# Modulation weights by feature: slices and latent job of group 0 made piece by piece

### What is the reference?

```python
c_act = jax.nn.silu(c)
x = layer_norm(x, ln_in_g, ln_in_b)                    # (1, 2048, 1024)
mod = c_act @ w_ada[l] + b_ada[l]                      # 1024 -> 6 * 1024
shift1, scale1, gate1, shift2, scale2, gate2 = [m[:, None, :] for m in jnp.split(mod, 6, axis=-1)]
h = x * (1.0 + scale1) + shift1
proj = h @ w_in[l]
sb_q, sb_k, sb_v, c_q, c_kv, k_rope = jnp.split(proj, split_at, axis=-1)
kv = rms_norm(c_kv, kv_norm_g[l]) @ w_ukv[l]           # latents c_kv: 256 columns, k_rope: 32
...                                                    # two kinds of attention, output projection,
...                                                    # LayerNorm, squared-ReLU MLP, LayerNorm
```

### Which lines change?

The host lays the first two modulations' weights out by feature: piece j (1 MB) holds, for the 128 features of slice j, all eight rows of each partition, for shift and scale. In `phase_begin` piece j is summed (five rows on VectorE, three directly on TensorE), shift and scale of slice j are taken, x of the slice is turned, h made and split, and TensorE runs the latent matmuls of the slice two pieces behind. The latent weights are loaded ahead of the pieces. Two key weight pieces are split at the end of the phase. `phase_keys` begins without the turns, slices and latent matmuls of group 0, splits weight pieces 2 and 3 beside the latent jobs' evacuation, and on ScalarE the later pieces stand at other places. Tiles that both phases use move to the outer scope.

```diff
-                sp.dma_start(A["x"][:, t, :], T["x"][t * P:(t + 1) * P, :]).then_inc(x_loaded[t], 16)
-            for n in range(SLOTS):
-                m, k = n // 4, n % 4 * 2
-                rows = T["w_ada"].rearrange("(p k) n -> p k n", k=KD)[:, k:k + 2, m * D:(m + 1) * D]
-                sp.dma_start(raw[:, n, :, :], rows).then_inc(raw_loaded[n], 16)
+                sp.dma_start(x[:, t, :], T["x"][t * P:(t + 1) * P, :]).then_inc(x_loaded[t], 16)
             for m in range(2):
                 sp.dma_start(lat_raw[:, lat_rows(m), :], T["w_lat"].rearrange("(k p) n -> p k n", p=P)[:, lat_rows(m), :]).then_inc(lat_loaded[m], 16)
-
-            for i, loaded in enumerate(A["raw_loaded"]):
-                sp.dma_start(A["raw"][:, i, :].rearrange("p (k n) -> p k n", k=KD), key_columns(T, i)).then_inc(loaded, 16)
+            for j in range(KD):
+                sp.dma_start(ada[:, j, :, :, :].rearrange("p r m f -> p (r m f)"), T["ada_first"][j]).then_inc(ada_loaded[j], 16)
+            for i, loaded in enumerate(raw_loaded):
+                sp.dma_start(weight_raw(i), key_columns(T, i)).then_inc(loaded, 16)
...
+            def weight_high(i):
+                act.wait_ge(raw_loaded[i], 16)
+                nc.scalar.activation(A["wk_h"][:, :, i * P:(i + 1) * P], weight_raw(i), ACT.Copy).then_inc(w_high, 1)
+
+            for k in range(KD):
+                act.wait_ge(turn_read, k + 1)
+                nc.scalar.activation(h_h[:, k, :], h_f[:, k % F_RING, :], ACT.Copy).then_inc(turn_high, 1)
+                if k >= KD - 2:
+                    weight_high(k - KD + 2)
...
-            pool.wait_ge(lat_high, 1)
-            nc.gpsimd.tensor_tensor(A["wl_l"][:, lat_rows(0), :], lat_raw[:, lat_rows(0), :], A["wl_h"][:, lat_rows(0), :].bitcast(F32), ALU.subtract).then_inc(lat_low, 1)
+            for m in range(2):
+                pool.wait_ge(lat_high, m + 1)
+                nc.gpsimd.tensor_tensor(A["wl_l"][:, lat_rows(m), :], lat_raw[:, lat_rows(m), :], A["wl_h"][:, lat_rows(m), :].bitcast(F32), ALU.subtract).then_inc(lat_low, 1)
+            for k in range(KD):
+                pool.wait_ge(turn_high, k + 1)
+                nc.gpsimd.tensor_tensor(h_l[:, k, :], h_f[:, k % F_RING, :], h_h[:, k, :].bitcast(F32), ALU.subtract).then_inc(turn_low, 1)
...
+            def sum_rows(j):
+                dve.wait_ge(ada_loaded[j], 16)
+                to = partial[:, j % 2, :, :]
+                own.step(nc.vector.tensor_scalar(to, ada[:, j, 0, :, :], c_act[:, 0:1], None, ALU.mult))
+                for r in range(1, SUMMED):
+                    step = nc.vector.scalar_tensor_tensor(out=to, in0=ada[:, j, r, :, :], scalar=c_act[:, r:r + 1], in1=to, op0=ALU.mult, op1=ALU.add)
+                    if r + 1 < SUMMED:
+                        own.step(step)
+                step.then_inc(partial_made, 1)
+
+            def modulation(j):
+                dve.wait_ge(mod_summed, j + 1)
+                shift_sum, scale_sum = sums[j % 2][:, j:j + 1], sums[j % 2][:, KD + j:KD + j + 1]
+                nc.vector.tensor_scalar(R["g1"][:, j:j + 1], scale_sum, cols[:, LNG_AT + j:LNG_AT + j + 1], gain0[:, j:j + 1], ALU.mult, ALU.add)
+                own.step(nc.vector.tensor_tensor(shift[:, j:j + 1], shift_sum, bias0[:, j:j + 1], ALU.add))
+                own.step(nc.vector.scalar_tensor_tensor(out=R["b1"][:, j:j + 1], in0=scale_sum, scalar=cols[:, LNB_AT + j:LNB_AT + j + 1], in1=shift[:, j:j + 1], op0=ALU.mult, op1=ALU.add))
+                dve.sem_inc(mod_taken, 1)
...
-                nc.vector.tensor_scalar(A["x"][:, t, :], A["x"][:, t, :], moments[:, t, 0:1], rstd[:, t:t + 1], ALU.subtract, ALU.mult)
-
-            for n in range(DIRECT, SLOTS):
-                m, k = n // PER_MOD, n % PER_MOD * 2
-                dve.wait_ge(raw_loaded[n], 16)
-                for b in range(2):
-                    if b == 0 and n in (DIRECT, PER_MOD):
-                        own.step(nc.vector.tensor_scalar(partial[:, m, :], raw[:, n, 0, :], c_act[:, k:k + 1], None, ALU.mult))
-                    else:
-                        own.step(nc.vector.scalar_tensor_tensor(out=partial[:, m, :], in0=raw[:, n, b, :], scalar=c_act[:, k + b:k + b + 1], in1=partial[:, m, :], op0=ALU.mult, op1=ALU.add))
-                if n % PER_MOD == PER_MOD - 1:
-                    dve.sem_inc(partial_made, 1)
...
-            dve.wait_ge(lat_high, 2)
-            nc.vector.tensor_tensor(A["wl_l"][:, lat_rows(1), :], lat_raw[:, lat_rows(1), :], A["wl_h"][:, lat_rows(1), :].bitcast(F32), ALU.subtract).then_inc(lat_low, 1)
+                nc.vector.tensor_scalar(x[:, t, :], x[:, t, :], moments[:, t, 0:1], rstd[:, t:t + 1], ALU.subtract, ALU.mult).then_inc(xhat_made, 1)
+            sum_rows(0)
+            for k in range(KD):
+                if k + 1 < KD:
+                    sum_rows(k + 1)
+                modulation(k)
+                dve.wait_ge(turned, k + 1)
+                at_least(dve, turn_low, k - F_RING + 1)
+                nc.vector.tensor_scalar(h_f[:, k % F_RING, :], ps_t[:, k % 2, :, :].rearrange("p a b -> p (a b)"), R["g1"][:, k:k + 1], R["b1"][:, k:k + 1], ALU.mult, ALU.add).then_inc(turn_read, 1)
+            for i in range(2):
+                dve.wait_ge(w_high, i + 1)
+                nc.vector.tensor_tensor(A["wk_l"][:, :, i * P:(i + 1) * P], weight_raw(i), A["wk_h"][:, :, i * P:(i + 1) * P].bitcast(F32), ALU.subtract).then_inc(w_low, 1)
...
-            pe.matmul(ps_col[:, 0:2 * KD], zeros[:, :], zeros[:, 0:2 * KD], start=True, stop=False, skip_group_check=True)
-
-            def add(m, features, column, last):
-                for j in range(KD):
-                    mm = pe.matmul(ps_col[:, m * KD + j:m * KD + j + 1], features[:, j * P:(j + 1) * P], column, start=False, stop=last, skip_group_check=True)
-                return mm
-
+            for bank in sums:
+                pe.matmul(bank[:, 0:2 * KD], zeros[:, :], zeros[:, 0:2 * KD], start=True, stop=False, skip_group_check=True)
+
+            def add(j, m, features, column, last):
+                return pe.matmul(sums[j % 2][:, m * KD + j:m * KD + j + 1], features, column, start=False, stop=last, skip_group_check=True)
+
+            def latents(k):
+                pe.wait_ge(turn_low, k + 1)
+                if k == 0:
+                    pe.wait_ge(lat_low, 2)
+                for t in range(4):
+                    rows = slice(t * P, (t + 1) * P)
+                    mm = products(pe, ps[:, t, 0:LATW], h_h[:, k, rows], h_l[:, k, rows], A["wl_h"][:, k, :], A["wl_l"][:, k, :], k == 0, k == KD - 1)
+                    if k == KD - 1:
+                        mm.then_inc(A["job_done"], 1)
+
+            pe.wait_ge(const_loaded, 32)
+            pe.wait_ge(xhat_made, 4)
             pe.wait_ge(c_made, 1)
-            for n in range(DIRECT):
-                pe.wait_ge(raw_loaded[n], 16)
-                for b in range(2):
-                    add(0, raw[:, n, b, :], R["c_act"][:, 2 * n + b:2 * n + b + 1], False)
-            for m in range(2):
-                pe.wait_ge(partial_made, m + 1)
-                mm = add(m, partial[:, m, :], R["ones"][:, 0:1], True)
-            mm.then_inc(mod_summed, 1)
+            for j in range(KD):
+                at_least(pe, turn_read, j - 1)
+                for t in range(4):
+                    mm = pe.transpose(ps_t[:, j % 2, t, :], x[:, t, j * P:(j + 1) * P], R["ident"][:, :])
+                mm.then_inc(turned, 1)
+                pe.wait_ge(ada_loaded[j], 16)
+                at_least(pe, mod_taken, j - 1)
+                for r in range(SUMMED, ROWS):
+                    for m in range(2):
+                        add(j, m, ada[:, j, r, m, :], c_act[:, r:r + 1], False)
+                if j >= AHEAD:
+                    latents(j - AHEAD)
+                pe.wait_ge(partial_made, j + 1)
+                for m in range(2):
+                    mm = add(j, m, partial[:, j % 2, m, :], R["ones"][:, 0:1], True)
+                mm.then_inc(mod_summed, 1)
+            for k in range(KD - AHEAD, KD):
+                latents(k)
 
 
 def stick_keys(R, i):
...
 
-            for k in range(KD):
-                slice_high(0, k)
-                if k % 2 == 1:
-                    weight_high(k // 2)
             for g in range(NG):
                 for t in range(4):
                     squares(g, LAT + t, t, KV_RANK)
                     if g == 0:
-                        weight_high(4 + t)
+                        weight_high(2 + t)
                 act.wait_ge(lvar_made, g + 1)
                 nc.scalar.activation(lroot[:, :], lvar[:, :], ACT.Sqrt).then_inc(lroot_made, 1)
                 for j in range(SBK, SBV):
                     key_high(g, j)
                     if g == 0 and j < SBK + 2:
-                        weight_high(8 + j - SBK)
+                        weight_high(6 + 2 * (j - SBK))
+                        weight_high(7 + 2 * (j - SBK))
                 act.wait_ge(var_made, g + 1)
```

(82 more changed lines are left out.)

### What did one profiled run look like?

The page is one execution under the profiler, slowest core; times in us unless marked ns, Lnnn a source line. Parts: engine busy times, 40 slices in busy tenths (PEclk is TensorE's granted clock), DMA queues, the critical chain, the costliest instruction groups (busy, mean ns, idle before and its releaser), DMA issues. The chain is left out here.

```text
span 974.1 us, 15724 instructions; the slowest of 8 cores (949.4 to 974.1 us)
## 1 busy us (share of the span) xinstructions
PE 833.4 (86%) x4718; PEld 729.5 (75%) x4718; DVE 567.5 (58%) x965; ACT 406.2 (42%) x766; POOL 317.4 (33%) x237
## 2 busy tenths in 40 slices
PE   3579899999999998674997986899987598999993
PEld 3568689888887986574886974688875497999992
DVE  4644882556368365444499897777746535333335
ACT  1144241125124214443675672566643453555540
POOL 0156121014012104530288686000017666334420
PEclk9999987888889999787999997999979698999997
DMA  8854895668477577776485460953049455566601
GB/s 257 275 142 145 222 268 151 130 186 232 112 160 244 141 202 224 230 229 236 141 234 178 154 220 17 299 195 113 2 132 290 157 163 165 158 191 195 193 2 43
DMA packets 89250, 171.24 MB, mean 176 GB/s; under 512 B 4144, under 2 KB 47184, under 8 KB 88016
## 3 DMA queue, kind: packets, MB, share of 16 engines
q1 hardware_dynamic: 89168, 170.24, 59.0%
HBM read 129.06 MB, written 41.16 MB: 175 GB/s over the span
## 5 line engine op out<-in xcount | busy, mean ns | idle before, releaser
L1596 POOL TENSOR_TENSOR f_up_l<-f_up_raw,f_up_h 128x2048 fp32r<-128x2048 f32 x16 | 74.6, 4666 | 89.4 <-ACT f_up_h L1550 89.4
L660 POOL TENSOR_TENSOR r_hq<-k_h_f,k_h_h 128x512 fp32r<-128x512 f32 (+1 forms) x40 | 48.8, 1232 | 93.0 <-ACT k_h_h L554 92.7
L1672 DVE TENSOR_TENSOR f_a_l<-f_act,f_a_h 128x256 fp32r<-128x256 f32 x32 | 29.7, 932 | 83.8 <-ACT f_a_h L1584 83.7
L106 PE MATMUL f_ps_u<-r_wk,f_up_h 128*128 128x256 f32 x256 | 73.0, 285 | 0.1
L107 PE MATMUL f_ps_u<-r_wk,f_up_l 128*128 128x256 f32 x256 | 72.8, 284 | 0.0
L108 PE MATMUL f_ps_u<-r_wk,f_up_h 128*128 128x256 f32 x256 | 72.8, 284 | 0.0
L1635 DVE TENSOR_TENSOR f_down_l<-r_down_raw,f_down_h 128x2048 fp32r<-128x2048 f32 x18 | 47.9, 2658 | 39.3 <-ACT f_down_h L1555 39.3
L660 POOL TENSOR_TENSOR k_lat_l<-k_h_f,k_lat_h 128x512 fp32r<-128x512 f32 (+1 forms) x11 | 12.2, 1134 | 163.7 <-ACT k_lat_h L554 163.7
L106 PE MATMUL k_ps<-k_h_h,k_wk_h 128*128 128x512 f32 (+1 forms) x160 | 61.9, 387 | 1.2 <-POOL r_hq L660 1.1
L107 PE MATMUL k_ps<-k_h_h,k_wk_l 128*128 128x512 f32 (+1 forms) x160 | 61.7, 386 | 0.0
L108 PE MATMUL k_ps<-r_hq,k_wk_h 128*128 128x512 f32 (+1 forms) x160 | 61.7, 386 | 0.0
(11 more groups left out here) (267 smaller groups left out, 2551.8 us busy)
## 6 DMA issues: line engine op xcount, KB each, us to landing
a_raw<-w_ada SPq DMA_DIRECT2D x32, 512.0 KB, 5.7
k_scratch<-k_keys SPq DMA_DIRECT2D x32, 512.0 KB, 5.4
v_scratch<-k_vals SPq DMA_DIRECT2D x32, 512.0 KB, 5.3
f_up_raw<-w_up SPq DMA_DIRECT2D x16, 1024.0 KB, 6.0
r_down_raw<-w_down SPq DMA_DIRECT2D x16, 1024.0 KB, 5.1
r_wk<-k_scratch SPq DMA_DIRECT2D x12, 1024.0 KB, 7.2
a_x<-x SPq DMA_DIRECT2D x16, 512.0 KB, 9.4
b_raw<-w_ada SPq DMA_DIRECT2D x8, 1024.0 KB, 21.1
```

The source lines that it names most:

```text
L106: pe.matmul(out, wh, xh, start=first, stop=False)
L660: nc.gpsimd.tensor_tensor(low_of(g, k), h_f[:, read(g, k) % F_RING, 0:columns_of(g)], high_of(g, k).bitcast(F32), ALU.subtract).then_inc(t ...
L1596: nc.gpsimd.tensor_tensor(up_l[:, i % SLOTS, :, :], up_raw[:, i % SLOTS, :, :], up_h[:, i % SLOTS, :, :].bitcast(F32), ALU.subtract).then_ ...
L1672: nc.vector.tensor_tensor(a_l[:, f % 3, :], act2[:, f % 2, :], a_h[:, f % 3, :].bitcast(F32), ALU.subtract).then_inc(al_made, 1)
```

### What were the times without the change?

| what | before |
|---|---|
| median of 3 runs | 965.55 us (965.14 to 965.99) |
| profiled execution, span of the slowest core | 974.1 us |
| spans of the 8 cores in it | 949.4 to 974.1 us |
| TensorE matmul (PE) busy | 833.4 us, 86% of the span |
| VectorE (DVE) busy | 567.5 us, 58% |
| ScalarE (ACT) busy | 406.2 us, 42% |
| GpSimd (POOL) busy | 317.4 us, 33% |
| granted clock, first 100 us | 1.0 |

### What happened to the run time?

Run time went up by 1.9%.

The changed kernel is slower: ratio 1.0191 to the kernel before, 95% interval 1.0158 to 1.0223, all of it above 1. Of 965.55 us that is 18.4 us more, 984.0 us. The profiled execution has 977.2 us on its slowest core, core 4.

What follows compares the result with a forecast made beforehand. TensorE was to bound the first phase, so the late weight ring has its tenth piece ready 15 or 16 us later; most reaches the end, a few us return if the clock falls later: 976 us, range 964 to 986.

Steps and rivals of the forecast that it cites:

- The chain of the ring: Key phase: ten weight pieces through two slots set the pace; tenth ready near 113 us, 15 or 16 later than before.
- The end of the first phase at 75 us: First phase: eight pieces from 20.9 us, sums done at 68.5, about 6 us more; keys start near 75, not 49.4.
- a bound by TensorE: First-phase pipeline: TensorE needs 6.4 us a piece, while a piece lands about every 3.3 us.
- What reaches the end: After the ring: most of the 15 or 16 us reaches the end; a few come back if the granted clock falls later.
- The way to the other side: First phase: one-column matmuls at twice the pace, end near 56 us, chain 4 us earlier, 961 us; faster given 0.15.

### Why was the prediction right, and where its sum was not?

The main cause, shown: weight pieces 2 to 9, which go through the two-slot ring (load, high half, low half), are loaded behind the barrier between the phases. With the change the first phase ends at 74.6 us instead of 49.2, the first of these loads is issued at 75.1 us instead of 57.1, and the last piece is ready at 113.6 us instead of 95.5 (means over cores). These 18.1 us reach the end; the kernel took 18.4 us more. The kernel before, with nothing changed but that SyncE held back these loads and what it issues behind them until some 74 us and that the pieces were split at the places of the changed kernel, took 1.0191 times its former time (1.0160 to 1.0222), as the change did (1.0158 to 1.0223), and its spans were 16.1 us longer where those of the change were 17.4. The changed kernel with two more pieces loaded and split ahead of the barrier got 8.6 of the 18.4 us back, although its first phase ended as late.

- **The chain of the ring (right, a little short).** The prediction said that the ring, and not TensorE's work, sets the pace in the first group of tokens; that it would start at 75.5 us and have its tenth piece ready near 113, 15 or 16 us later than before. It started at 75.1 us on the mean, and the tenth piece came 18.1 us later. The ring was said to take 37 us instead of 39.8, because two of its pieces go out together; it took 38.6 us and 38.4 before on the mean (40.4 and 39.8 on the slowest cores), so nothing was saved there. TensorE waits where it was said to wait, 11.6 us for the value weights and 11.2 at the rotary turn (core 4).
- **The end of the first phase at 75 us (right number by luck, wrong step).** The prediction had TensorE bound the pipeline of the eight modulation pieces at 6.4 us a piece, from 20.9 us on, done with the sums at 68.5 us and with the last slice 6 us later. Three terms were off and cancelled. The start was 26.7 us, since the normalisation of x took 8.12 us, and not 2.98, beside GpSimd's split of the latent weights. The pace was 5.31 us, and VectorE's: five operations of the sum, three of the modulation and h; the sums were done at 64.9 us. The rest took 9.4 us, not 6: TensorE waited 2.98 us for the low half of a slice, and most of the last 24 latent matmuls ran at the lower clock level. TensorE's piece took 3.93 us once its clock was at the higher level; 6.4 added one-column matmuls timed at the lower level (0.44 us each) to latent matmuls timed at the higher. With all eight rows summed on VectorE, and six matmuls fewer a piece, a slice took 7.08 us and the key phase started 13.3 us later, which is the opposite of what a bound by TensorE would do.
- **How near TensorE was.** With three rows on VectorE and five on TensorE the key phase started 14.7 us later: TensorE then ran without a pause, its granted clock between 0.63 and 0.72 from 50 to 80 us. In the changed kernel itself TensorE needed 4.99 us a piece over six pieces, and on one of the eight cores it held up two slices. So a bound by TensorE was no idle thought; it was just not the bound with five rows, but for those two slices.
- **What reaches the end (mis-sized).** The prediction took some 5 us off in case the granted clock falls later on and waiting early gives some of it back. Hardly anything came back: the loss was 18.0 us at the latents' turn, 17.6 at 427 us and 17.4 at the end of the spans, and from 140 to 900 us the granted clock of core 4 was 0.94 in both kernels. The loss was 18.4 us where 10.5 stood in the forecast, 984.0 us against 976, still inside 964 to 986: some 5 us of the gap are this term, the rest the ring.
- **The way to the other side (half true).** The strongest rival of the prediction had the one-column matmuls run at twice the pace between denser work and the first phase end near 56 us. They did run at nearly twice the pace: twelve records (six matmuls) took 2.55 us at 27.6 us and 1.40 us at 47.1 us. But the phase ended at 74.6 us, because VectorE held the pace.

### What carries over to other kernels?

When work is moved under a load ahead of a barrier, look at what the next phase loads behind it: here the DMA engines had next to nothing to do from about 47 to 75 us while eight weight pieces waited for the phase to end, and loading two of them ahead gave 8.6 us back. Follow the chain that sets the pace after the barrier (ring, split, store order) before counting the matmuls saved. And price small matmuls at the clock level that the rows show at that place; a pipeline of two engines has to be balanced at both levels.

### What did the runs show of the hardware?

- VectorE is slower while GpSimd splits. Four sums with two SBUF inputs took 2.25 us when GpSimd was idle and 3.22 with one GpSimd subtraction of 1.26 us beside them; the normalisation of x took 8.12 instead of 2.98 us beside the split of the latent weights, and 2.98 again when the split came later. The Trainium skill (SBUF — State Buffer, Who interferes with whom) says that a VectorE instruction with two SBUF inputs, or in a 2-port mode, and a GpSimd instruction that reads SBUF shut each other out, and that in a 2-port mode the one that comes second is blocked for the whole instruction. These numbers agree: the 0.97 and 5.14 us that were added are no more than the 1.26 and 6.73 us of the GpSimd instructions beside. Which mode the normalisation ran in, no trace here shows.
- The matmuls of 320 columns followed each other after 0.267 us at the lower level and 0.147 at the higher. The Trainium skill (TensorE: Matmul & The Clock Gate, Wait — 56ns, not 53.3ns?) has columns over 1.2 GHz when cold, and columns over 2.4 GHz and about 2.5 ns when warm; the first agrees; the second, an estimate of 0.136 us by that page, is under the 0.147 measured, and the measurement decides.
- The granted clock of the stretch from 26 to 43 us of the changed kernel reads 1.00 although its matmuls ran at the pace of the lower level until 41 us. At the start of this kernel the steps between matmuls, not that column, tell the level.
- TensorE kept busy does not have to stay at the higher level: with three rows on VectorE and five on TensorE it had no pause from 30 to 80 us, yet from 45 us on steps of 0.147 and of 0.267 us took turns, and the granted clock was 0.72, 0.63 and 0.69 in the stretches of 10 us from 50 to 80.
